# Two thirds of a modulation product moved from TensorE to GpSimd in a hybrid decoder block on one Trainium2 core

## The chip, the core and the metric

The kernel runs on one core of a Trainium2 chip. The core has five engines with a queue of instructions each: PE (TensorE, matrix products into PSUM), DVE (VectorE), ACT (ScalarE), POOL (GpSimd) and SP (SyncE, which only issues DMA transfers here). Engines wait for one another by semaphores. The metric is the device time of one execution in microseconds (us); lower is better. All tensors are float32.

## What is computed

One layer of a decoder block on 512 tokens of width 1024. A vector `c` gives six rows of 1024 numbers that shift, scale and gate the two halves of the layer. Cut to what matters:

```python
ada = silu(c) @ w_ada + b_ada                 # w_ada: 1024 x 6144
shift1, scale1, gate1, shift2, scale2, gate2 = split(ada, 6)
u = rms_norm(h) * (1 + scale1) + shift1
u_ssm, q, k, v, q_idx, k_idx, w_idx, g_ssm, g_attn = split(u @ w_in)
y_ssm  = s5_mixer(u_ssm)                      # state-space scan in four rounds
y_attn = dsa_attention(q, k, v, q_idx, k_idx, w_idx)   # each query sees its 128 best keys
mixed = sigmoid(g_ssm) * (y_ssm @ w_proj_ssm) + sigmoid(g_attn) * (y_attn @ w_proj_attn)
h = h + gate1 * (mixed @ w_out)
u2 = rms_norm(h) * (1 + scale2) + shift2
h = h + gate2 * moe_ffn(u2)                   # 64 experts, 8 per token
```

Only shift1 and scale1 (part 0 of `ada`, 2048 numbers) are wanted early. Part 1 (gate1, shift2) and part 2 (scale2, gate2) are wanted only behind `mixed @ w_out`.

## The kernel before

The program is written out by hand, one instruction list for each engine. Its stages in order of time are: the norm and the projections; four rounds of the state-space scan, interleaved with the index scores of the sparse attention (115 to 211 us); the projection of q (211 to 239); the attention of four blocks of 128 queries (241 to 365); the GLU (`("glu", m)`), the two output projections (`("pa", d)`, `("ps", d)`) with the last four gate projections between them (365 to 462); `mixed @ w_out` (`("out", t, n)`); routing; and from some 570 us on the experts, whose weights stream in to the end.

The modulation product on TensorE is cut into twelve pieces of 2 MB. Piece n (`ada_piece`, L1649 to L1662) multiplies `silu(c)`, held in `csil`, with two k-rows of 2048 columns of `w_ada`. Its eight products write four column groups of bank 5, so that four run side by side (row L1660 of a timeline). Pieces 0 to 3 are part 0, at the start. Pieces 4 to 6 stand in front of scan rounds 0 to 2 (`s5_apply`), piece 7 behind the projection of q, and pieces 8 to 11 in the attention, as steps `("A", n)` of `steps_of_attention`. After four pieces DVE adds the bias (`ada_row`, L1136) and SP sends the four rows through a DRAM buffer and back as rows broadcast to all partitions (`rows_of_part`, L491 and L496).

`steps_of_attention` is the order of TensorE's work in the attention: N are logits by query, M a mask turned, X maxima turned, L logits by key (L1843, L1847), V values (L1857), F a filler: one projection of a gate from `GATE_FILLS`, eight products of 128x512 (L1641). DVE has an order of its own: `top_k` (L1223, L1224: rounds of MAX8 and MATCH_REPLACE8), `mask(i)` (L1255, a TENSOR_SCALAR, and L1256, a TENSOR_TENSOR, with all operands in SBUF), `largest` (L1265, L1267), `spread` (L1273), `masked` (L1286), `attended` (L1292, L1293). In front of `mask(1)` stands a TENSOR_SCALAR of 4x4 (L1295). Behind the GLU four TENSOR_TENSORs (L1333) with both inputs in SBUF make `y2T`, and the second product of the output projections waits for them (`y2_ok`).

Groups of products take turns in five PSUM banks; a group begins when the one five places ahead has been taken out. The weights of this part come through three slots of 2 MB of the tile `ring` (`stream_items`, `STREAM_SLOT`), loaded by SP in a fixed order; a slot is refilled when its last reader is done. GpSimd builds the scan's tables (`s5_tables`, L677, L751, L758, L767) up to 187 us, writes masks at 214 to 217 us, and is then idle until 484 us.

## Time and profile before

| what | us |
|---|---|
| median of 3 runs (lowest, highest) | 1207.03 (1206.59, 1209.61) |
| span of the profiled execution | 1204.7 |
| PE busy | 1121.7 (93%) |
| DVE busy | 525.7 (44%) |
| POOL busy | 234.2 (19%) |
| ACT busy | 180.6 (15%) |

The profiled execution's own time is its span of 1204.7 us, plus the little that lies around it: the median of the runs is 2.3 us above the span. A line of a timeline gives start, length, engine, source line, operation, output and inputs, the count of merged instructions and, in brackets, how long the engine had been idle and who released it. A float32 product of 128x512 appears as two records.

### The profile page before, as it was taken

How to read it: one execution, taken by the hardware profiler on the slowest of the kernel's cores; microseconds unless marked ns; L12 is line 12 of the kernel's file. 1: busy time of each engine (PE TensorE's matmuls, PEld its weight loads, DVE VectorE, ACT ScalarE, POOL GpSimd, SP SyncE). 2: the span in 40 equal slices, each digit the busy share in tenths (PEclk: the TensorE clock that was granted, in tenths of full speed). 3: DMA queues.
4: the chain of work that ended last, by engine and by line, in shares of the span. 5: the costliest groups of instructions: out<-in, count | busy, mean ns of one | idle time of the engine just before them, and what ended most of it. 6: DMA issues, size and time to landing. Idle time of an engine off the chain costs nothing.

```text
span 1204.7 us, 14773 instructions
## 1 busy us (share of the span) xinstructions
PE 1121.7 (93%) x5570; PEld 492.9 (41%) x5571; DVE 525.7 (44%) x1143; ACT 180.6 (15%) x385; POOL 234.2 (19%) x245
## 2 busy tenths in 40 slices
PE   4799899989999999999899999999998999997967
PEld 1345456443333444444333443444443343343322
DVE  0296766987833113446523233333333233232236
ACT  6212323240223000120000000000000000000001
POOL 6866492000000000020011111111111111111100
PEclk9999988999999999999999999999999999998989
DMA  9860530450341322027899999999999999998678
GB/s 343 219 208 24 179 108 16 157 210 31 140 175 51 124 88 70 39 76 291 350 407 423 415 418 415 410 420 419 418 421 406 406 420 391 412 387 365 251 304 334
DMA packets 87032, 323.45 MB, mean 268 GB/s; under 512 B 29400, under 2 KB 32472, under 8 KB 57264
## 3 DMA queue, kind: packets, MB, share of 16 engines
q1 hardware_dynamic: 67072, 282.93, 59.4%
q0 software_dynamic: 13488, 36.23, 7.7%
q10 hardware_dynamic: 6400, 3.33, 1.1%
q8 instruction: 45, 0.74, 0.2%
q14 instruction: 27, 0.22, 0.1%
HBM read 305.53 MB, written 28.33 MB: 277 GB/s over the span
## 4 chain that ended last, share of the span: by engine, by line
PE 62%; DMA 23%; DVE 10%; issue 2%; SPq 2%; ACT 1%; ACTq 0%; POOL 0%; DVEq 0%; POOLq 0%
PE ps L1641 18%; PE ps L2025 12%; PE ps L2054 5%; DMA ring<-in_w_exp_up 5%; DMA XT<-u_rows,idx 5%; PE ps L1900 5%; PE ps L1992 5%; PE ps L1614 4%; DMA ADA<-in_w_exp_down 3%; DMA ring<-in_w_exp_down 3%; PE ps L1761 2%; DMA XT<-expert_rows 2%; PE ps L2036 2%; DMA ADA<-in_w_exp_up 2%; DMA ring<-in_w_ada 2%
## 5 line engine op out<-in xcount | busy, mean ns | idle before, releaser
L2025 PE MATMUL ps<-ring,XT 128*32 128x512 f32 (+1 forms) x1152 | 218.2, 606 | 10.8 <-DMA ADA<-in_w_exp_up 6.5
L1641 PE MATMUL ps<-uTs,ring 128*128 128x512 f32 (+1 forms) x416 | 185.5, 602 | 1.3 <-DVE sm L1267 1.3
L1473 DVE TENSOR_TENSOR uTs<-uTs,ps 128x256 f32<-128x256 f32 x44 | 18.5, 421 | 256.1 <-ACT uTs L1083 256.1
L1641 PEld LDWEIGHTS ps<-uTs,ring 128*128 128x128 f32 (+1 forms) x416 | 77.9, 191 | 100.6 <-issue 100.1
L822 POOL DMA_INDIRECT XT<-u_rows,idx x45 | 45.8, 1019 | 360.8 <-DVE idx L1462 342.1
L2054 PE MATMUL ps<-ring,uTs 128*32 128x512 f32 (+1 forms) x576 | 109.1, 596 | 3.9 <-DVE uTs L1477 2.3
L1521 DVE SCALAR_TENSOR_TENSOR uTs<-ps,gat,ADA 128x512 f32<-128x512 f32 x88 | 62.0, 746 | 113.8 <-PE ps L2054 79.2
L2025 PEld LDWEIGHTS ps<-ring,XT 128*32 128x32 f32 (+1 forms) x1152 | 63.5, 120 | 115.6 <-issue 112.7
L1083 ACT ACTIVATE uTs<-ps 128x256 f32<-128x256 f32 x44 | 16.9, 385 | 479.5 <-PE ps L2025 332.0
L2025 PE MATMUL ps<-ADA,XT 128*32 128x512 f32 (+1 forms) x320 | 87.7, 604 | 0.0
L1992 PE MATMUL ps<-ring,XT 128*128 128x512 f32 x192 | 84.4, 592 | 0.0
L828 POOL DMA_INDIRECT expert_rows<-uTs,adx x44 | 44.8, 1019 | 147.0 <-DVE uTs L1521 147.0
L1614 PEld LDWEIGHTS ps<-ident,XT 128*128 128x128 f32 x400 | 48.7, 187 | 43.7 <-DMA XT<-u_rows,idx 31.4
L1614 PE MATMUL ps<-ident,XT 128*128 128x128 f32 x400 | 56.3, 284 | 6.6 <-DMA XT<-u_rows,idx 4.0
L796 POOL DMA_DIRECT2D u_rows<-XT x4 | 2.4, 612 | 308.7 <-DVE XT L1358 308.7
L1900 PE MATMUL ps<-ring,UB 128*128 128x512 f32 x128 | 55.7, 593 | 0.0
L1992 PEld LDWEIGHTS ps<-ring,XT 128*128 128x128 f32 x192 | 35.7, 191 | 40.2 <-issue 40.2
L677 POOL TENSOR_TENSOR ring<-ring 128x512 f32<-128x512 f32 (+4 forms) x31 | 41.0, 1324 | 43.0 <-ACT UB L972 25.2
L2054 PEld LDWEIGHTS ps<-ring,uTs 128*32 128x32 f32 (+1 forms) x576 | 30.1, 118 | 45.4 <-issue 44.0
L2036 PE MATMUL ps<-ring,uTs 128*128 128x512 f32 x96 | 44.3, 604 | 0.0
L2054 PE MATMUL ps<-ADA,uTs 128*32 128x512 f32 (+1 forms) x160 | 43.6, 596 | 0.0
L1641 PE MATMUL ps<-XT,ring 128*128 128x512 f32 x96 | 42.9, 594 | 0.6 <-DVE XT L1333 0.6
(356 smaller groups left out, 1380.3 us busy)
## 6 DMA issues: line engine op xcount, KB each, us to landing
ring<-in_w_exp_gate SPq DMA_DIRECT2D x52, 1024.0 KB, 14.7
ring<-in_w_exp_up SPq DMA_DIRECT2D x52, 1024.0 KB, 21.6
ring<-in_w_exp_down SPq DMA_DIRECT2D x52, 1024.0 KB, 23.5
ring<-in_w_ada SPq DMA_DIRECT2D x12, 2048.0 KB, 11.5
ring<-in_w_in SPq DMA_DIRECT2D x7, 2048.0 KB, 8.8
ADA<-in_w_exp_gate SPq DMA_DIRECT2D x12, 1024.0 KB, 16.1
ADA<-in_w_exp_up SPq DMA_DIRECT2D x12, 1024.0 KB, 22.7
ADA<-in_w_exp_down SPq DMA_DIRECT2D x12, 1024.0 KB, 24.3
```

The source lines that it names most:

```text
L677: link(E.tensor_tensor(o, x, y, op))
L822: E.indirect_dma_start(xg[par], None, U2D, bass.IndirectOffsetOnAxis(idx[:, col:col + 1], 0), bounds_check=SEQ - 1, oob_is_err=False).then ...
L828: E.indirect_dma_start(YD, bass.IndirectOffsetOnAxis(adx[:, col:col + 1], 0), y, None, bounds_check=SEQ * EK - 1, oob_is_err=False).then_i ...
L1521: ins = V.scalar_tensor_tensor(ye[par][:, c], ps[6 + n][:, :], gat[:, col:col + 1], GATE2[:, c], ALU.mult, ALU.mult)
L1614: return nc.tensor.transpose(o, i, ident[0:k, 0:k])
L1641: ins = mm(b[0:rows_, 0:cols], l, r, start=(k == 0), stop=(k == len(chunks) - 1))
L1761: ins = mm(b[:, :], uT[:, k, P * t:P * (t + 1)], w[:, k], start=(k == 0), stop=(k == KD - 1))
L1900: ins = mm(b[:, :], mixT[:, k, P * t:P * (t + 1)], w[n][:, k], start=(k == 0), stop=(k == KD - 1))
L1992: ins = mm(a3(ps[0][:, :], 2), xgT[par][:, k], wgu[r][:, k], start=(k == 0), stop=(k == KD - 1))
L2025: ins = mm(a3(ps[0][c, :], 2), xgT[par][:, k, c], wgu[r][:, k], start=(k == 0), stop=(k == KD - 1))
L2036: ins = mm(ps[6 + n][:, :], hTe[:, k], a3(wdn[r], 2)[:, k, 512 * n:512 * (n + 1)], start=(k == 0), stop=(k == 1))
L2054: ins = mm(ps[6 + n][c, :], hTe[:, k, c], a3(wdn[r], 2)[:, k, 512 * n:512 * (n + 1)], start=(k == 0), stop=(k == 1))
```

## The change

Pieces 4 to 11 are gone from TensorE and from SP's stream. GpSimd does parts 1 and 2 itself: it waits until the last scan has rotated, loads `w_ada` in 16 pieces of 1 MB (128x2048) from its own queue into two halves of the tile `H`, multiplies each by its column of `csil` and adds it to a sum of 128x2048 in `ADA`. The first piece of a part is one multiplication, the other seven are two operations. It then issues the reload of `x` into `H`, which SP issued before. TensorE adds up the 128 partitions of each sum with four products against ones (`ada_reduce`), part 1 after the second of the last four gate projections and part 2 after the fourth. DVE's two bias additions move behind columns 3 and 7 of the mixing, and SP's `rows_of_part` to behind the loads of `w_out`. The slots of the stream are dealt out in turn. In the attention three fillers are split in two halves of four products: `("f", i)` is the first half and stands where a piece of the modulation stood, `("F", i)` is then the second.

```diff
-    o = [("N", 0, 0, 1), ("N", 1, 0, 2), ("M", 0), ("M", 1), ("F", 0), ("X", 0), ("X", 1), ("A", 8)]
-    o += [("L", 0, 0), ("L", 1, 0), ("L", 1, 1), ("F", 1), ("V", 0, 0), ("N", 2, 0, 2), ("M", 2), ("F", 2), ("N", 2, 2, 4)]
+    o = [("N", 0, 0, 1), ("N", 1, 0, 2), ("M", 0), ("M", 1), ("F", 0), ("X", 0), ("X", 1), ("f", 1)]
+    o += [("L", 0, 0), ("F", 1), ("L", 1, 0), ("L", 1, 1), ("V", 0, 0), ("N", 2, 0, 2), ("M", 2), ("F", 2), ("N", 2, 2, 4)]
...
-    o += [("A", 10), ("A", 11), ("L", 3, 0), ("L", 3, 1), ("F", 7), ("V", 3, 0), ("L", 3, 2), ("V", 3, 1), ("L", 3, 3)]
+    o += [("f", 7), ("L", 3, 0), ("F", 7), ("L", 3, 1), ("V", 3, 0), ("L", 3, 2), ("V", 3, 1), ("L", 3, 3)]
...
+    o = [("A", n) for n in range(4)] + [("ssm", 0), ("misc", 0), ("qi", 0), ("gs", 0), ("q", 0), ("ga", 0), ("gs", 1)]
+    o += [("glu", 0), ("pp", 0), ("ga", 1), ("pp", 1), ("out", 0), ("out", 1), ("sh", 0), ("shd", 0)]
...
+STREAM_SLOT = [(n + 2) % 3 for n in range(len(ITEMS))]
...
+        part_sum = [None, ADA[:, 2048:4096], ADA[:, 4096:6144]]
+        ada_piece_of = [Hw[:, 0:2048], Hw[:, 2048:4096]]
...
                 load(g)
-                if g == ("ga", 1):
-                    rows_of_part(2)
+                if g[0] == "out":
+                    rows_of_part(1 + g[1])
...
+            def load_piece(n):
+
+                pool.dma_start(ada_piece_of[n % 2], wada_k[:, n % KD, 2048 * (1 + n // KD):2048 * (2 + n // KD)]).then_inc(piece_in[n % 2], 16)
+
+            pool.wait_ge(S["rotated"], NQ)
+            for n in range(2):
+                load_piece(n)
+            for n in range(2 * KD):
+                b, part, k = n % 2, 1 + n // KD, n % KD
+                pool.wait_ge(piece_in[b], 16 * (n // 2 + 1))
+                if k == 0:
+                    last = E.tensor_scalar(part_sum[part], ada_piece_of[b], csil[:, 0:1], None, ALU.mult)
+                else:
+                    link(E.tensor_scalar(ada_piece_of[b], ada_piece_of[b], csil[:, k:k + 1], None, ALU.mult))
+                    last = E.tensor_tensor(part_sum[part], part_sum[part], ada_piece_of[b], ALU.add)
+                last.then_inc(S["ada_added"], 1)
+                pool.wait_ge(S["ada_added"], n + 1)
+                if n + 2 < 2 * KD:
+                    load_piece(n + 2)
+            pool.dma_start(H[:], a["x"][0].rearrange("(t p) d -> p t d", p=P)).then_inc(S["x_again"], 16)
...
+                if d == 3:
+                    ada_row(1)
+            ada_row(2)
...
+            def ada_reduce(part):
+
+                pe.wait_ge(S["ada_row"], part)
+                pe.wait_ge(S["ada_added"], KD * part)
+                for q in range(4):
+                    ins = mm(ps[5][32 * q:32 * (q + 1), :], ones[:, 0:32], part_sum[part][:, 512 * q:512 * (q + 1)], start=True, stop=True)
                 ins.then_inc(S["ada_sum"], 1)
...
             def s5_apply(q):
-                if 1 <= q < 3:
-                    ada_piece(4 + q)
...
                     projection_t(name, 4 * half + d, w, P * d)
-
-            ada_piece(4)
+                    if d == 1:
+                        ada_reduce(1)
+                ada_reduce(2)
...
-            ada_piece(7)
...
+                elif kind == "f":
+                    fill(early(GATE_FILLS[i]), i, 0, KD // 2)
+                    half_filled.append(i)
                 else:
-                    name, d = GATE_FILLS[i]
-                    projection_t(name, d, a3(arrived(pe, (name, d // 4)), 8), P * (d % 4))
+                    end(fill(begin(GATE_FILLS[i]), i, KD // 2 if i in half_filled else 0, KD))
```

Lines shift: in the changed kernel a filler is L1890, a logit by key L1866 and L1870, the values L1880, the maximum of a bank L1282, `mask` L1272 and L1273, the 4x4 operation L1312.

GpSimd's queue from its last masks on, before (the next thing is the transfer of `u2`):

```order
L785 IOTA ring 128x384
L785 IOTA ring 128x512
L796 DMA u_rows<-XT 128x1024 x4
L800 DMA UB<-in_router_bias 128x64
L801 IOTA UB 128x192
```

and in the changed kernel, where the pattern of its last three rows goes on through 16 pieces:

```order
L782 IOTA ring 128x384
L782 IOTA ring 128x512
L793 DMA H<-in_w_ada 128x2048 x2
L802 TENSOR_SCALAR ADA<-H,sm 128x2048
L793 DMA H<-in_w_ada 128x2048
L804 TENSOR_SCALAR H<-H,sm 128x2048
L805 TENSOR_TENSOR ADA<-ADA,H 128x2048
```

What moved: 16 multiplications and 14 additions of 128x2048 now stand in a stretch in which GpSimd had nothing.

TensorE at the start of the attention, from the turned masks of blocks 0 and 1 on, before:

```order
L1614 MATMUL ps<-ident,ring 128x128 x3
L1641 MATMUL ps<-uTs,ring 128x512 x8
L1614 MATMUL ps<-ident,sm 4x128 x4
L1660 MATMUL ps<-ring,sm 32x512 x8
L1843 MATMUL ps<-XT,kT 128x512 x2
L1847 MATMUL ps<-GB,ones 128x512 x2
L1843 MATMUL ps<-XT,kT 128x512 x2
L1847 MATMUL ps<-GB,ones 128x512 x2
L1843 MATMUL ps<-XT,kT 128x512 x2
L1847 MATMUL ps<-GB,ones 128x512 x2
L1641 MATMUL ps<-uTs,ring 128x512 x8
L1857 MATMUL ps<-ring,vw 64x512 x2
```

and in the changed kernel:

```order
L1632 MATMUL ps<-ident,ring 128x128 x3
L1890 MATMUL ps<-uTs,ring 128x512 x8
L1632 MATMUL ps<-ident,sm 4x128 x4
L1890 MATMUL ps<-uTs,ring 128x512 x4
L1866 MATMUL ps<-XT,kT 128x512 x2
L1870 MATMUL ps<-GB,ones 128x512 x2
L1890 MATMUL ps<-uTs,ring 128x512 x4
L1866 MATMUL ps<-XT,kT 128x512 x2
L1870 MATMUL ps<-GB,ones 128x512 x2
L1866 MATMUL ps<-XT,kT 128x512 x2
L1870 MATMUL ps<-GB,ones 128x512 x2
L1880 MATMUL ps<-ring,vw 64x512 x2
```

What moved: piece 8 is gone, the second filler is cut in two and stands around the first logits by key, and nothing is left between the last of these and the values.

DVE where the second top-k ends and the masks begin, before:

```order
L1224 MATCH_REPLACE score<-sm,score 128x384
L1136 TENSOR_TENSOR ADA<-ADA,ps 128x512
L1295 TENSOR_SCALAR sm<-ident 4x4
L1255 TENSOR_SCALAR score<-score 128x256
L1256 TENSOR_TENSOR ring<-ring,score 128x256
L1265 TENSOR_TENSOR ps<-ps,ring 128x512
```

and in the changed kernel:

```order
L1242 MATCH_REPLACE score<-sm,score 128x384
L1312 TENSOR_SCALAR sm<-ident 4x4
L1272 TENSOR_SCALAR score<-score 128x256
L1273 TENSOR_TENSOR ring<-ring,score 128x256
L1282 TENSOR_TENSOR ps<-ps,ring 128x512
```

What moved: only the bias addition is gone from here.

## Rows read from the trace of the kernel before

**Rows 1.** Busy time by stage: start:end, length, PE PEld DVE ACT POOL, granted clock, DMA

```profile
115.00:211.00 96.00, 89.48 (x637) 53.70 (x638) 64.24 (x110) 29.23 (x70) 46.98 (x33) 0.89 0.33 103
240.00:345.00 105.00, 98.96 (x410) 40.64 (x404) 80.89 (x128) 24.00 (x68) 0.00 (x0) 0.98 0.32 120
```

**Rows 2.** Timeline of DVE in the attention: masks and waits for TensorE

```profile
241.92 0.29 DVE L1255 TENSOR_SCALAR score<-score 128x256 f32<-128x256 f32 x1
...
244.49 0.70 DVE L1265 TENSOR_TENSOR ps<-ps,ring 128x512 f32<-128x512 f32 x1 [1.82 <-PE ps L1814]
...
265.16 0.36 DVE L1255 TENSOR_SCALAR score<-score 128x384 f32<-128x384 f32 x1
...
278.77 0.57 DVE L1265 TENSOR_TENSOR ps<-ps,ring 128x384 f32<-128x384 f32 x1 [8.52 <-PE ps L1814]
...
315.71 0.69 DVE L1256 TENSOR_TENSOR ring<-ring,score 128x512 f32<-128x512 f32 x1
```

**Rows 3.** Timeline of PE in the attention: the second filler, the last turned mask

```profile
268.90 7.13 PE L1641 MATMUL ps<-uTs,ring 128*128 128x512 f32 x16
...
318.33 0.66 PE L1614 MATMUL ps<-ident,ring 128*128 128x128 f32 x4
```

**Rows 4.** Timeline of DVE: y2T behind the GLU

```profile
379.24 3.88 DVE L1333 TENSOR_TENSOR XT<-XT,ring 128x512 f32<-128x512 f32 x4 [9.91 <-PE ps L1641]
```

**Rows 5.** Timeline of PE: start, us, instruction; pieces 5, 6, 7 and waits

```profile
131.97 0.44 PE L1728 MATMUL ps<-ring 128*64 128x128 f32 x4 [1.93 <-DMA ring<-ADA]
...
141.73 3.20 PE L1660 MATMUL ps<-ring,sm 128*32 128x512 f32 x16
144.86 2.00 PE L1707 MATMUL ps<-ring 128*128 128x64 f32 x16
...
167.63 3.64 PE L1660 MATMUL ps<-ring,sm 128*32 128x512 f32 x16
...
195.23 3.67 PE L1707 MATMUL ps<-ring 128*128 128x64 f32 x16
...
239.04 1.92 PE L1660 MATMUL ps<-ring,sm 128*32 128x512 f32 x16
```

**Rows 6.** Timeline of SP's transfers: the loads of pieces 5 and 6

```profile
117.30 0.89 SPq L465 DMA_DIRECT2D ring<-in_w_ada  x2
```

**Rows 7.** GpSimd by line and form: count, busy us, mean ns, idle before

```profile
L751 POOL TENSOR_TENSOR ring<-ring 128x1024 f32<-128x1024 f32 x2 | 4.8, 2381 | 0.2
...
L796 POOL DMA_DIRECT2D u_rows<-XT x4 | 2.4, 612 | 308.7 <-DVE XT L1358 308.7
...
L712 POOL TENSOR_SCALAR ring<-ring,sm 128x288 f32<-128x288 f32 x1 | 1.0, 1004 | 0.1
...
L440 POOL TENSOR_SCALAR score<-score 128x288 f32<-128x288 f32 x1 | 0.4, 434 | 0.1
...
L711 POOL TENSOR_SCALAR score<-score,sm 128x32 f32<-128x32 f32 x1 | 0.4, 376 | 0.1
```

**Rows 8.** Timeline of GpSimd: its last masks

```profile
215.37 1.26 POOL L785 IOTA ring<- 128x256 f32 x3
```

**Rows 9.** DMA issues: count, KB each, median us from issue to landing

```profile
ring<-in_ssm_w_glu SPq DMA_DIRECT2D x1, 1024.0 KB, 5.6
```

**Rows 10.** Timeline of DVE beside a busy (76, 146) and an idle (126) GpSimd

```profile
76.38 1.48 DVE L444 TENSOR_TENSOR ring<-ring,H 128x512 f32<-128x512 f32 x1
...
126.30 0.69 DVE L444 TENSOR_TENSOR ring<-ring,H 128x512 f32<-128x512 f32 x1
...
146.97 0.69 DVE L1183 TENSOR_TENSOR XT<-ps,H 128x512 f32<-128x512 f32 x1 [0.34 <-PE ps L1707]
```

**Rows 11.** Timeline of DVE: the wait ahead of the first output tile

```profile
469.41 0.69 DVE L1353 TENSOR_TENSOR ADA<-ps,ADA 128x512 f32<-128x512 f32 x1 [4.29 <-PE ps L1900]
```

**Rows 12.** Timelines of DVE and of GpSimd at the start of the program

```profile
18.36 0.16 DVE L1146 TENSOR_TENSOR sm<-sm 128x4 f32<-128x4 f32 x1
...
17.88 0.94 POOL L443 TENSOR_SCALAR ring<-score 128x288 f32<-128x288 f32 x1
```

More of the change, by code:

```diff
@@ L240, in build @@
         vwT = ADA[0:72, 0:512]
[L241 removed]
+        ada_rows = [ADA[:, 2048:2560], ADA[:, 6144:6656], ADA[:, 6656:7168]]
         scT64 = ADA[0:NE, 1024:1536]
@@ L312, in build @@
         S = {}
-        for n in """x_in c_in b_in norm_in lam_in ct_in bt_in dt_in dsk_in bglu_in bias_in consts
-                c_silu dt_exp angles sines squares u_tile ada_sum ada_row ada_out ada_in pool_turn u_perm inverse root empties ov_em b_ok ba_ok ca_ok w2_ok phase_args phases zeros place_ok sums_ok scan_zero g1_in rstd_ok modulation u_ok_v u_ok_s gates_ok toeplitz
+        for n in """x_in x_again c_in norm_in lam_in ct_in bt_in dt_in dsk_in bglu_in bias_in consts
+                c_silu ada_added dt_exp angles sines squares u_tile ada_sum ada_row ada_out ada_in pool_turn u_perm inverse root empties ov_em b_ok ba_ok ca_ok w2_ok phase_args phases zeros place_ok sums_ok scan_zero g1_in rstd_ok modulation u_ok_v u_ok_s gates_ok toeplitz
                 u_rows u_chunks rotated relu_done causal dist max_zero minus_ok mask_ok prob av_done y_att y2_ok mixed h_out
-                u2_tile u2_rows masks chosen ranked weighed ids_ok slots shared hbase heads
+                u2_tile u2_rows masks chosen ranked weighed ids_ok slots
                 group_done out_scalar out_vector vector_o scalar_o pool_o
@@ L324, in build @@
         gathered = [ctx.enter_context(nc.semaphore(f"gathered{n}")) for n in range(2)]
+        piece_in = [ctx.enter_context(nc.semaphore(f"ada_piece_in{n}")) for n in range(2)]
         b_in = [ctx.enter_context(nc.semaphore(f"b_in{n}")) for n in range(3)]
@@ L1134, in ada_row @@
                 dve.wait_ge(b_in[part], 64)
-                dve.wait_ge(S["ada_sum"], 4 * (part + 1))
+                dve.wait_ge(S["ada_sum"], 4 + part)
                 V.tensor_tensor(ada_rows[part], ada_rows[part], ps[5][:, :], ALU.add).then_inc(S["ada_row"], 1)
@@ L1654, in ada_piece @@
                     pe.wait_ge(S["c_silu"], 1)
-                elif j == 0:
-                    pe.wait_ge(S["ada_row"], part)
                 for k in range(2):
@@ L1858, in values, with fill @@
                 ins.then_inc(S["av_done"], 1)
+            half_filled = []
+            def fill(b, i, k0, k1):
+                name, d = GATE_FILLS[i]
+                w = a3(arrived(pe, (name, d // 4)), 8)
+                for k in range(k0, k1):
+                    ins = mm(b[:, :], w[:, k, P * (d % 4):P * (d % 4 + 1)], uT[:, k], start=(k == 0), stop=(k == KD - 1))
+                return ins
             for step in steps_of_attention():
```

21 lines of the change are left out of this document (4 added, 17 removed).

## The prediction

> **What bounds the kernel now.** I read the table of stages first, then the chain of waits, then the timelines of TensorE and DVE side by side. The experts from 570 us on only shift with what lies ahead of them. In the scan rounds, 115 to 211 us, TensorE is busy for 89.5 of 96 us at a granted clock of 0.89, and in the attention for 99.0 of 105 us while DVE is busy for 80.9 and GpSimd not at all [rows 1]. That looks like a TensorE bound with GpSimd free. But the chain of waits runs through DVE for most of 244 to 324 us: DVE waits 1.82 us at 244 for its first logits, and 8.52 us at 278 for TensorE, which was on a filler; between 278.8 and 327.5 it never waits [rows 2, 3]. So the attention has stretches of both bounds: TensorE up to the first logits, DVE to 270, a filler on TensorE to 278, then DVE. Behind the GLU, DVE's four operations for y2T end at 383.1 and TensorE waits for them [rows 4].
>
> **Scan rounds: minus 6.9.** Piece 4 is hidden today: the products that follow its round wait until 131.97 for a transfer [rows 5]. That transfer was in line behind two loads of pieces, 4 MB, issued at 117.3 [rows 6]; the changed stream has one load of 2 MB there, so both causes go and this point moves to where TensorE is ready, 128.1 (the piece's 1.9 earlier than its 130.0), a gain of 3.8. Pieces 5 and 6 take 3.20 and 3.64 us, not 1.92 as piece 7 does, since TensorE had idled among the index scores and stands at its lower clock [rows 5]. Without them the scan's first products inherit that clock, as they do at 195 where no piece stands in front: 3.67 us instead of 2.00 [rows 5]. Net, piece 5 gives 3.2 - 1.7 - 0.2 = 1.3 and piece 6, with the same loss, 1.8. Sum 6.9 at the end of round 3. Bounds: 4.1, if the clock is lost longer, and 7.8, if GpSimd's tables become the limit instead. Piece 7 stands alone on TensorE: 1.9 more, 8.8 at the first logits. DVE's two top-k start 6.9 earlier and it then has 1.0 us in hand (its bias addition and wait there, 1.3, are gone too).
>
> **What GpSimd takes.** An addition of 128x2048 is twice the 2.38 us of 128x1024 less a fixed 0.2: 4.55. A multiplication by a column has its form in two rows: 0.376 us for 32 numbers and 1.004 for 288, so 2.45 ns a number and 5.3 us for 2048 [rows 7]. With 0.1 behind each and 0.6 to issue a load, a piece is 10.7; the two first pieces cost 6.1 each, the last two 10.0: 2 x 6.1 + 12 x 10.7 + 2 x 10.0 = 160.5. It starts when the masks are written, 216.6 - 6.9 = 209.7 [rows 8], plus 1.2 for two issues and 5.6 for 1 MB to land [rows 9], some 216. End: 376.5, and with some 3 us lost to DVE in between, 379.5. The sums are wanted by TensorE at about 420 and 434: 40 us of cover. A piece lands in 5.6 us and has over 10.
>
> **What GpSimd does to DVE.** A DVE operation with both inputs in SBUF took 1.48 us while GpSimd worked and 0.69 while it was idle; one with an input in PSUM took 0.69 in the middle of GpSimd's products [rows 10]. A pair that arrives in a multiplication (half the time) waits half of it and the whole addition, 7.2; one that arrives in an addition waits 2.3 and slips into the gap of 0.8 in which the next load is issued. Mean 5; bounds 0 and 9.9, the two in full.
>
> Mask 1: 5.0 less the 1.0 in hand: the 8.8 shrink to 4.8. Mask 2: the filler that kept TensorE to 276 is now half gone ahead of it. TensorE has its half filler from 254.8, the first logits by key, the other half to 263.5 and two banks to 265.5. DVE's mask ends at 265.16 - 4.8 + 0.95 + 5.0 = 266.3 and frees the next bank at 266.9, where it was 266.98 before. From there to the values there were 9.0 us with the whole filler [rows 3]; now 2.0. So the next logits come at 270.7 instead of 277.8: minus 7.1, and the wait costs little, because it takes the place of the 8.52 in which DVE idled [rows 2]. Mask 3: DVE runs without a gap from there, 7.1 early plus 5.0 of wait: it ends at 316.4 - 2.1 = 314.3, and TensorE, which would be ready 9.0 early (piece 9's 1.9 too), turns the mask at 314.4 instead of 318.33 [rows 2, 3]: minus 3.9. Piece 9 so gives nothing. The first half of the last filler stands for pieces 10 and 11 (3.57 for 3.64), and its second half of 3.57 instead of 7.13 saves 2.4, the rest being lost to exponentials that come too late for the last values. The attention ends 6.3 early. Without any contention the same steps give 16.4.
>
> y2T starts at 379.24 - 6.3 = 372.9, and GpSimd has its last multiplication until 374.8 and its last addition until 379.5. The first operation waits for the one, the second for the other, the other two follow: ready at 382.0 instead of 383.1. Of 6.3 there remain 1.1. GpSimd's end decides here: whatever the attention wins, y2T is not ready before about 2.5 us behind it, unless four waits are through earlier.
>
> The two reductions are half a piece of 1.92 each: plus 1.9 on a TensorE that has no idle time there. In the output stage DVE waits 4.29 us for its first tile at 469.4 [rows 11]; the rows of part 2 now leave only behind the last mixing and land 8 to 13 us later (4.3 us of broadcast after the write), some 5 to 9 late, but TensorE needs the first turned tile only at 503, and DVE has 4.8 us free per tile. Cost nothing; bound 3. The reload of `x` starts at 380 and is wanted at 470.
>
> Sum: -1.1 + 1.9 = +0.8 on the profiled 1204.7, 1205.5 us; the median lies 2.3 above the span: 1207.9, say **1208**.
>
> **Rivals.** *A (faster): a multiplication on GpSimd does not hold DVE up.* The row for it: an addition of two SBUF inputs took its ordinary 0.16 us in the middle of a multiplication of 0.94 us [rows 12]. Against: it is four numbers wide, and 288 numbers may have been read ahead. Then a mask waits only for additions, 1.1 on average: the first is covered, the next logits come 12.1 early, mask 3 takes back 1.1, the attention ends 15.2 early, y2T meets one addition, 2.3 on average: -15.2 + 2.3 + 1.9 = -11: 1196. The Trainium skill's page SBUF — State Buffer, section Who interferes with whom, says the opposite of this row: the pair of ports is locked for the whole instruction of whoever comes first. By that rule the forecast stands, by the row rival A; the page also speaks against the change as such.
>
> *B (faster): the multiplication is cheaper.* With two operations in one instruction the row is 0.434 us for 288 numbers [rows 7]; at that pace, 1.5 ns a number, 2048 take 3.1, and if 0.2 of it is fixed, 1.9. A piece is 7.3, GpSimd ends at 326, and y2T is free. A mask waits 2.9: -8.8 + 1.9 = -6.9 at the logits, -10.3 behind the fillers, -7.4 behind mask 3, -9.8 at the end, +1.9: -8: 1199. The Trainium skill's GPSIMD Engine Reference, section Engine selection, calls one-input operations roughly line-rate, which would be this case; the row of the right form says 2.45 ns.
>
> *C (slower): GpSimd ends late and y2T pays in full.* The point is 381 us: each us behind it is lost. If the multiplication scales by its 288-number row as a whole, 2048/288 x 1.004 = 7.1 us, GpSimd ends at 379.5 + 16 x 1.8 = 408. Each of the four operations then waits, 3 + 3 x 5.9 = 21 us: -6.3 + 21 + 1.9 = +16: 1223.
>
> *D (slower): top-k waits as well.* Some 150 operations, one for each of GpSimd's 30: DVE would stand still until GpSimd is done, over 100 us. *E: the late rows of part 2 or the reload hold up the output stage*, +3 to +6: 1212. *F: the waits fall into gaps*: up to -14: 1194.
>
> **How the numbers follow.** Forecast 0.46, from -4 to +8 as phases fall; A 0.21; B 0.10; C 0.14; D 0.02; E 0.04; F 0.03. A measurement can tell 0.3%, 3.6 us. Faster by more: 0.06 of the forecast's, 0.20 of A, 0.08 of B, 0.02 of F: 0.36. Slower: 0.13, and C, D, E: 0.32. Within: 0.32. The range takes in A and most of C: 1194 to 1221; the forecast's own is 1204 to 1216.
>
> **What would show it.** In the changed profile: multiplications of 5.3 and additions of 4.55 us on GpSimd, their last at 379; L1272 and L1273 of several us each where the operation itself is 0.3 to 0.7; DVE's L1282 at 279 starting near 271.7; L1333's successor at 373 lasting 9 us; the scan's last products 6.9 early. Wrong if the masks cost nothing (A), if GpSimd is done by 330 (B) or after 385 (C).

## The result, and the profile after

The changed kernel takes 1214.99 us (median of 4 runs, 1214.20 to 1218.33), the kernel before 1207.12 us on the same chip (4 runs, 1206.59 to 1209.61): ratio 1.0070, 95% interval 1.0055 to 1.0084. It is slower by 7.9 us. The profiled execution of the changed kernel was its longest, with a span of 1216.6 us against 1204.7, so the traces differ by 11.9 us where the medians differ by 7.9. The stages below are read from these two traces and so overstate the loss by some 3 us (10.9 to the last turned tile of the output).

The stages first, as in [rows 1] (start:end, length, busy PE, PEld, DVE, ACT, POOL, granted clock, DMA):

```profile
115.00:211.00 96.00, 92.09 (x599) 59.35 (x598) 70.10 (x120) 31.25 (x78) 46.90 (x33) 0.84 0.18 48
240.00:345.00 105.00, 90.03 (x288) 36.82 (x287) 87.02 (x123) 20.98 (x64) 100.28 (x30) 0.90 0.36 128
```

In the attention TensorE has lost four pieces and is busy for 90.0 instead of 99.0 us, at a granted clock of 0.90 instead of 0.98. The stage is not shorter: TensorE now idles and slows down where it worked before. GpSimd is busy for 100 of the 105 us. Its lines by group (count, busy us, mean ns, idle before), and its last instructions in the timeline:

```profile
L804 POOL TENSOR_SCALAR H<-H,sm 128x2048 f32<-128x2048 f32 x14 | 76.2, 5443 | 1.2 <-DMA H<-in_w_ada 0.6
L805 POOL TENSOR_TENSOR ADA<-ADA,H 128x2048 f32<-128x2048 f32 x14 | 63.4, 4528 | 1.2
```

The end of its timeline:

```profile
374.95 5.44 POOL L804 TENSOR_SCALAR H<-H,sm 128x2048 f32<-128x2048 f32 x1
380.48 4.50 POOL L805 TENSOR_TENSOR ADA<-ADA,H 128x2048 f32<-128x2048 f32 x1
385.28 0.83 POOL L810 DMA_DIRECT2D H<-in_x  x1 [0.30 <-POOL ADA L805]
```

GpSimd ends at 385.0. What it does to DVE is best seen at mask 1. DVE's timeline there:

```profile
237.46 4.96 DVE L1312 TENSOR_SCALAR sm<-ident 4x4 f32<-4x4 f32 x1
242.46 0.29 DVE L1272 TENSOR_SCALAR score<-score 128x256 f32<-128x256 f32 x1
242.78 4.61 DVE L1273 TENSOR_TENSOR ring<-ring,score 128x256 f32<-128x256 f32 x1
247.43 0.70 DVE L1282 TENSOR_TENSOR ps<-ps,ring 128x512 f32<-128x512 f32 x1
```

GpSimd's timeline beside it:

```profile
236.95 5.45 POOL L804 TENSOR_SCALAR H<-H,sm 128x2048 f32<-128x2048 f32 x1
242.48 4.63 POOL L805 TENSOR_TENSOR ADA<-ADA,H 128x2048 f32<-128x2048 f32 x1
```

GpSimd's multiplication ends at 242.40, and DVE's operation on 16 numbers ends at 242.42. The next DVE operation fits into the gap of 0.08 us in front of the addition. The third meets the addition and ends 0.28 us behind it. Three operations that take 0.88 us by themselves took 9.93. The other waits, in DVE's timeline:

```profile
310.90 1.29 DVE L1303 TENSOR_TENSOR ring<-ps,ring 128x512 f32<-128x512 f32 x2 [2.39 <-PE ps L1870]
...
318.16 2.05 DVE L1272 TENSOR_SCALAR score<-score 128x512 f32<-128x512 f32 x1
...
382.63 6.06 DVE L1349 TENSOR_TENSOR XT<-XT,ring 128x512 f32<-128x512 f32 x4 [9.90 <-PE ps L1659]
...
483.51 1.23 DVE L1364 SCALAR_TENSOR_TENSOR ADA<-ADA,GB 128x1024 f32<-128x1024 f32 x1 [7.98 <-DMA ADA<-modulation_rows]
```

TensorE's timeline:

```profile
249.00 2.08 PE L1837 MATMUL ps<-kT,XT 64*128 64x256 f32 x8 [7.09 <-DVE sm L1284]
...
253.28 9.59 PE L1890 MATMUL ps<-uTs,ring 128*128 128x512 f32 x16 [0.71 <-DVE sm L1284]
...
321.81 2.08 PE L1837 MATMUL ps<-kT,XT 64*128 64x512 f32 x4 [6.37 <-DVE ring L1303]
...
388.74 6.70 PE L1659 MATMUL ps<-XT,ring 128*128 128x512 f32 x8 [2.79 <-DVE XT L1349]
```

TensorE idles 7.09 us at mask 1 and 6.37 at mask 3, and what follows runs slower: the eight products at 388.74 take 6.70 us at a granted clock of 0.54, where the same eight take 3.70 in the kernel before and 3.70 at a granted clock of 1.00 in e2 and e12 (labels of the next table). The wait of 7.98 us for the broadcast rows at 483 costs nothing: the distance from the fifth mixing to the last turned tile of the output is unchanged (next table, last column), and so is that to the first (61.6 us in both).

**A ledger by stage.** The program passes the same marks in every kernel of this study, so each trace can be cut at them. The columns are differences of starts, in us, from one profiled execution each: first products of scan round 0 (a time, not a length); four rounds; projection of q, with piece 7; turned y to the first whole filler (filler 0); from there to the last `values`; to DVE's first multiplication of the mixing; to its fifth; to the last turned tile of the output. The medians leave out three slow executions: 1666.73 and 1931.08 us of e3, and 2306.39 us of e9.

| kernel | start | rounds | q | to filler 0 | attention | y2T | gates | output | median |
|---|---|---|---|---|---|---|---|---|---|
| before | 131.97 | 79.41 | 29.51 | 9.54 | 112.83 | 23.65 | 54.93 | 85.17 | 1207.12 |
| changed | 128.21 | 80.57 | 27.66 | 16.84 | 113.37 | 28.83 | 57.32 | 85.17 | 1214.99 |
| e1_fill_only | 129.38 | 80.67 | 27.66 | 10.45 | 110.26 | 23.64 | 57.32 | 85.18 | |
| e2_f4_whole | 129.16 | 80.93 | 27.66 | 17.23 | 113.21 | 25.96 | 57.32 | 85.18 | 1215.15 |
| e3_small_ops | 128.69 | 79.76 | 27.66 | 10.45 | 110.25 | 25.67 | 57.32 | 85.17 | 1208.78 |
| e4_after_mask1 | 126.77 | 79.75 | 27.66 | 10.44 | 120.00 | 33.33 | 57.32 | 85.17 | 1221.90 |
| e5_idle_pieces | 130.06 | 84.48 | 27.66 | 17.01 | 113.28 | 25.97 | 57.32 | 85.17 | 1218.72 |
| e6_no_split | 130.12 | 80.63 | 27.67 | 17.31 | 111.26 | 30.44 | 57.32 | 85.17 | 1217.56 |
| e7_small_f4 | 128.92 | 80.89 | 27.66 | 10.45 | 107.63 | 24.32 | 57.32 | 85.17 | 1201.62 |
| e8_busy_waits | 129.86 | 80.98 | 27.66 | 17.51 | 115.44 | 25.18 | 57.32 | 85.17 | 1217.01 |
| e9_small256_f4 | 126.94 | 79.71 | 27.66 | 10.44 | 107.62 | 27.29 | 57.32 | 85.17 | 1203.77 |
| e10_before_splits | 133.75 | 80.65 | 29.52 | 9.45 | 111.43 | 23.65 | 54.93 | 85.18 | 1208.98 |
| e11_small_whole | 128.88 | 81.05 | 27.66 | 10.45 | 112.93 | 29.33 | 57.32 | 85.17 | 1210.09 |
| e12_small_f4_again | 127.83 | 79.91 | 27.67 | 10.44 | 107.62 | 24.18 | 57.33 | 85.17 | 1202.68 |

The start and the rounds differ from one execution to another though the work is the same: 126.77 to 130.12 us and 79.71 to 81.05 us in the eleven traces without pieces in the rounds. Differences below some 1.5 us in these two columns say nothing.

### The profile page after: what moved, and what is told of

Its sections match the earlier page's. It is cut to its first block, busy times and chain, and to the rows that moved or that the text cites. A ratio compares the mean times of both kernels' runs of the same rounds, so it can differ in the third digit from the quotient of the medians.

```text
span 1216.6 us, 14590 instructions
## 1 busy us (share of the span) xinstructions
PE 1125.7 (93%) x5458; PEld 499.3 (41%) x5459; DVE 542.8 (45%) x1143; ACT 180.7 (15%) x385; POOL 393.8 (32%) x292
## 4 chain that ended last, share of the span: by engine, by line
PE 64%; DMA 20%; DVE 10%; issue 2%; SPq 2%; ACT 1%; POOL 0%; DVEq 0%; POOLq 0%
PE ps L1659 14%; PE ps L2058 12%; PE ps L2087 6%; DMA XT<-u_rows,idx 6%; DMA ring<-in_w_exp_up 5%; PE ps L1890 5%; PE ps L1632 5%; PE ps L1933 5%; PE ps L2025 4%; DMA ring<-in_w_exp_down 3%; PE ps L1783 2%; DMA XT<-expert_rows 2%; DMA ring<-in_w_ada 2%; DMA ADA<-in_w_exp_up 2%; DVE score L1242 2%
## 5 line engine op out<-in xcount | busy, mean ns | idle before, releaser
L1659 PE MATMUL ps<-uTs,ring 128*128 128x512 f32 (+1 forms) x288 | 130.1, 610 | 0.0
L1659 PEld LDWEIGHTS ps<-uTs,ring 128*128 128x128 f32 (+1 forms) x288 | 54.7, 193 | 68.8 <-issue 68.2
L804 POOL TENSOR_SCALAR H<-H,sm 128x2048 f32<-128x2048 f32 x14 | 76.2, 5443 | 1.2 <-DMA H<-in_w_ada 0.6
L805 POOL TENSOR_TENSOR ADA<-ADA,H 128x2048 f32<-128x2048 f32 x14 | 63.4, 4528 | 1.2
L1890 PE MATMUL ps<-uTs,ring 128*128 128x512 f32 x128 | 60.1, 620 | 1.1 <-DVE sm L1284 0.7
L1659 PE MATMUL ps<-XT,ring 128*128 128x512 f32 x96 | 45.9, 628 | 2.8 <-DVE XT L1349 2.8
```

The costliest lines, as they stand in the source:

```text
L804: link(E.tensor_scalar(ada_piece_of[b], ada_piece_of[b], csil[:, k:k + 1], None, ALU.mult))
L805: last = E.tensor_tensor(part_sum[part], part_sum[part], ada_piece_of[b], ALU.add)
L1659: ins = mm(b[0:rows_, 0:cols], l, r, start=(k == 0), stop=(k == len(chunks) - 1))
L1890: ins = mm(b[:, :], w[:, k, P * (d % 4):P * (d % 4 + 1)], uT[:, k], start=(k == 0), stop=(k == KD - 1))
```

## The experiments

Theory 1 is that the loss is DVE waiting for whole GpSimd instructions, at mask 1, mask 3 and y2T. Theory 2 is about the split fillers, theory 3 about the scan rounds, theory 4 about the clock behind a stall. Each ratio is to runs of the kernel before on the same chip.

### Fills in place of arithmetic

```diff
-                    link(E.tensor_scalar(ada_piece_of[b], ada_piece_of[b], csil[:, k:k + 1], None, ALU.mult))
-                    last = E.tensor_tensor(part_sum[part], part_sum[part], ada_piece_of[b], ALU.add)
+                    link(E.memset(ada_piece_of[b], 1.0))
+                    last = E.memset(part_sum[part], 1.0)
```

> The changed kernel with each multiplication and each addition of GpSimd replaced by a fill of the same 128x2048 tile with ones: no tile is read. The loads, the two reductions and the split projections stay; the sums of parts two and three are left out, so the modulation is not the reference's. Theory 1 (the loss is VectorE waiting for whole GpSimd instructions, at mask 1, mask 3 and y2T, and the low TensorE clock that follows each stall): if a fill doesn't hold VectorE, the mask 1 pair takes 1 us instead of 10, TensorE's wait of 7.1 us ahead of the first half batch of logits falls below 1, y2T takes 3.9 instead of 6.1, and the time is 1200 to 1206. What is left against the kernel before is then -4.5 at yT, +2.4 for the second half of projection 4, -3.4 for projection 7 and +2.3 for the reductions. Rival (the loss comes with the moved instructions and the 1 MB transfers, not with GpSimd's work): 1213 to 1217, as the changed kernel.

The whole time of e1, 1529 us, tells nothing: the modulation is another one, so routing and experts see other data, which I had not thought of. Up to the routing the trace can be read. Its DVE timeline at mask 1:

```profile
238.72 0.53 DVE L1312 TENSOR_SCALAR sm<-ident 4x4 f32<-4x4 f32 x1
239.28 1.95 DVE L1272 TENSOR_SCALAR score<-score 128x256 f32<-128x256 f32 x1
241.27 0.43 DVE L1273 TENSOR_TENSOR ring<-ring,score 128x256 f32<-128x256 f32 x1
```

The fill of GpSimd beside it:

```profile
239.29 1.80 POOL L805 MEMSET ADA<- 128x2048 f32 x1
```

A fill holds DVE's TENSOR_SCALAR too (1.95 instead of 0.29), but it lasts 1.8 us and not 5. The TENSOR_TENSOR of mask 2, with both inputs in SBUF, ran inside a fill and took its ordinary 0.56 us:

```profile
263.54 0.56 DVE L1273 TENSOR_TENSOR ring<-ring,score 128x384 f32<-128x384 f32 x1
```

GpSimd's fill beside it:

```profile
263.35 1.90 POOL L805 MEMSET ADA<- 128x2048 f32 x1
```

In the ledger the last turned tile comes 13.4 us earlier than in the changed kernel and 2.5 us earlier than in the kernel before. So the loads, the moved instructions and the reductions are not what made the change slow: GpSimd's long instructions are. The rival fell. Whether their length or their reading counts, e1 alone can't tell, since a fill is shorter and reads nothing; the next run changes the length alone.

### Shorter GpSimd instructions

```diff
+                    for c in range(0, 2048, 512):
+                        last = E.tensor_tensor(part_sum[part][:, c:c + 512], part_sum[part][:, c:c + 512],
+                                               ada_piece_of[b][:, c:c + 512], ALU.add)
-                    last = E.tensor_tensor(part_sum[part], part_sum[part], ada_piece_of[b], ALU.add)
```

The two multiplications are cut in the same way.

> The changed kernel with each GpSimd operation of 128x2048 cut into four of 128x512, issued one behind the other with one wait behind the fourth. Theory 1 (VectorE waits for the GpSimd instruction that is under way, and gets its turn between two): each waiting VectorE operation waits 1.4 us at most, mask 1 with the 4x4 in front of it 1.5 to 4 instead of 10 us, the first logits come 5 to 8 us earlier and the time is 1202 to 1209. Rival (VectorE waits until GpSimd's queue of four has run out): the waits stay near 5 us and the time is 1214 to 1218. A cost that both share: GpSimd's piece may grow from 10.98 us by 6 fixed costs of some 0.1 us each, so that it ends at 390 to 400 instead of 385.

e3: 1208.78 us (7 runs, 1204.44 to 1211.30), ratio 1.0022 (1.0010 to 1.0034) to the kernel before, 6.2 us below the changed kernel. DVE's timeline at mask 1:

```profile
237.25 0.80 DVE L1316 TENSOR_SCALAR sm<-ident 4x4 f32<-4x4 f32 x1
238.09 0.30 DVE L1276 TENSOR_SCALAR score<-score 128x256 f32<-128x256 f32 x1
238.42 0.42 DVE L1277 TENSOR_TENSOR ring<-ring,score 128x256 f32<-128x256 f32 x1
```

GpSimd's groups (count, busy us, mean ns, idle before):

```profile
L806 POOL TENSOR_SCALAR H<-H,sm 128x512 f32<-128x512 f32 x56 | 87.3, 1572 | 0.7
L809 POOL TENSOR_TENSOR ADA<-ADA,H 128x512 f32<-128x512 f32 x56 | 72.3, 1321 | 1.2
```

DVE gets its turn between two instructions of the queue, though GpSimd waits for nothing there: the rival fell. Mask 1 costs 1.5 instead of 9.9 us, and the stretch to filler 0 falls from 16.84 to 10.45, the value that it has with no GpSimd work at all (e4). The price: four multiplications take 6.3 us where one took 5.4. This shows theory 1.

### GpSimd starts behind mask 1

```diff
+            pool.wait_ge(S["mask_ok"], 1)
             for n in range(2 * KD):
```

> The changed kernel with one wait more on GpSimd: its first multiplication waits until mask 1 is written (its first two loads are issued as before). Theory 1: mask 1 takes 1 us, TensorE doesn't wait 7.1 us ahead of the first half batch of logits and keeps its clock, and projection 0 ends 9 to 11 us earlier than in the changed kernel. GpSimd then ends at 405 to 415 instead of 385, still ahead of the reductions at some 420 to 430; y2T and the mixing of the first four projections meet its operations, which may cost 0 to 5. Time 1205 to 1211. Rival (what mask 1 lost is not what set the end, the later stalls are): 1213 to 1217.

e4: 1221.90 us, ratio 1.0130 (1.0115 to 1.0144): slower still, outside both expectations. Mask 1 is free, as foreseen, and DVE pays elsewhere. Its timeline:

```profile
259.44 4.53 DVE L1273 TENSOR_SCALAR score<-score 128x384 f32<-128x384 f32 x1
...
309.74 4.63 DVE L1273 TENSOR_SCALAR score<-score 128x512 f32<-128x512 f32 x1
314.41 4.86 DVE L1274 TENSOR_TENSOR ring<-ring,score 128x512 f32<-128x512 f32 x1
...
380.59 12.01 DVE L1350 TENSOR_TENSOR XT<-XT,ring 128x512 f32<-128x512 f32 x4 [9.91 <-PE ps L1660]
```

TensorE's timeline behind mask 3:

```profile
320.14 2.08 PE L1838 MATMUL ps<-kT,XT 64*128 64x512 f32 x4 [13.12 <-DVE ring L1304]
```

Of the changed kernel's exposed operations, mask 2 and mask 3 had met GpSimd near the end of an instruction (0.8 and 1.6 us of wait). Here the phase is another, mask 2 waits 4.2 and mask 3 8.4, TensorE stands for 13.1 us, and y2T takes 12.0 us, since GpSimd now works until 402.4 and all four operations meet it. A phase moved is not a wait removed.

### Filler 4 in one piece

```diff
-("X", 2), ("f", 4), ("L", 2, 0), ("F", 4), ("L", 2, 1), ("V", 2, 0)
+("X", 2), ("L", 2, 0), ("L", 2, 1), ("F", 4), ("V", 2, 0)
```

> The changed kernel with gate projection 4 in one piece again, in its place of before (behind both logit pairs of query tile 2); projections 1 and 7 stay split. Theory 2 (its second half between the two logit pairs made VectorE wait 2.39 us at 310.90 and cost about that much): the wait at the second masked pair of tile 2 falls below 0.5, mask 3 comes 2 to 2.5 us earlier and the time is 1212 to 1213.5. Rival (the 2.4 us come back as a longer wait for the maxima of tile 2, or ahead of mask 3 behind GpSimd): 1214.5 to 1216, no change.

e2: 1215.15 us, ratio 1.0078 (1.0064 to 1.0091): no gain, as the rival said. The wait of 2.39 us is gone, and mask 3 has grown from 2.05 to 4.70 in DVE's timeline:

```profile
317.21 4.70 DVE L1272 TENSOR_SCALAR score<-score 128x512 f32<-128x512 f32 x1
321.94 0.69 DVE L1273 TENSOR_TENSOR ring<-ring,score 128x512 f32<-128x512 f32 x1
```

This alone doesn't refute theory 2, since the long instruction takes back what the order gives. The next run has both edits.

> The kernel with GpSimd's operations cut into four of 128x512, and projection 4 in one piece again. Theory (with the waits for GpSimd small, mask 3 is written at once, so the 2.4 us that VectorE waited at the second masked pair of tile 2 are gained on the path): mask 3 and the product behind it 2 to 2.5 us earlier than in the kernel with small operations alone (312.8 becomes 310.3 to 310.8), and the time 2 to 2.5 us below it, 1206 to 1208.5, at or just under the kernel before in spite of the two reductions. Rival (the other bound of that stretch, TensorE's projections, keeps the end where it is): less than 1 us below it, 1209 to 1210.5.

e7: 1201.62 us (7 runs, 1197.33 to 1203.10), ratio 0.9944 (0.9925 to 0.9964): faster than both kernels (0.6% below the kernel before), and outside both expectations. The attention is 2.6 us shorter than with small instructions alone (107.63 against 110.25), which is the price of that split. The stage of y2T gives 1.4 more in these two traces. The median fell by more, 7.2 us; the rest I can't place in a stage. Run again:

> The kernel with GpSimd's operations of 128x512 and projection 4 whole, run again beside the three others: 1200 to 1203.5, a ratio of 0.993 to 0.997 to the kernel before if the gain is one of the kernel, and about 1 if it was one of that chip and hour.

e12: 1202.68 us, ratio 0.9959 (0.9943 to 0.9974): the gain is the kernel's. What is left of the waits, in its timeline of DVE at mask 3:

```profile
307.48 0.58 DVE L1276 TENSOR_SCALAR score<-score 128x512 f32<-128x512 f32 x1
308.09 1.64 DVE L1277 TENSOR_TENSOR ring<-ring,score 128x512 f32<-128x512 f32 x1
```

The same timeline at y2T:

```profile
369.45 4.42 DVE L1353 TENSOR_TENSOR XT<-XT,ring 128x512 f32<-128x512 f32 x4 [9.91 <-PE ps L1663]
```

Cut once more, into eight of 128x256:

> As the kernel with operations of 128x512 and projection 4 whole, but cut into eight of 128x256. From the cut so far (an operation of 2048 numbers a partition 5.45 and 4.55 us, four of 512 together 6.2 and 4.95 us, so 0.1 to 0.25 us for each cut) a piece would take 13.0 to 13.7 us and GpSimd end at 427 to 438 instead of 407. Theory 1 (the wait of a VectorE operation is at most one GpSimd instruction): mask waits below 0.8 us each, but the second reduction, due at about 424 us, waits for GpSimd by 3 to 12 us: 1203 to 1212. Rival (nothing waits there, and the shorter waits are a gain): 1199.5 to 1201.5.

e9: 1203.77 us, ratio 0.9979 (0.9964 to 0.9995). A piece takes 12.9 us without the issue of its load, GpSimd ends at 427.3 (5.50 us for eight additions, 7.21 for eight multiplications), and the second reduction starts at 428.8, so nothing waits for it, and this part of theory 1's forecast failed. But no mask got cheaper (the stretches to filler 0 and of the attention are the same to 0.01 us), and y2T took 27.3 instead of 24.2 us, with TensorE at a granted clock of 0.67 behind a wait of 2.55 us. Its interval and that of 128x512 overlap; 256 is no gain.

### What the splits and the offload are worth apart

> The changed kernel with all three split projections whole again, in their places of before. Theory 2b (the split of 7 earned 2.4 to 3.4 us by filling TensorE's wait for the spread maxima of tile 3, the split of 1 some 1, and that of 4 cost 2.4): against the kernel with only projection 4 whole the end of the attention comes 2.4 to 4.5 us later; against the changed kernel the time is 1215 to 1218. Rival (a half projection in a wait only moves the wait, as with projection 4): within 1 us of the changed kernel and of the one with projection 4 whole. The phase at which mask 1, mask 3 and y2T meet GpSimd's operations moves the whole time by up to 5 us either way in both theories; the interval from the first product behind mask 3 to the end of the attention is what tells them apart.

e6: 1217.56 us, ratio 1.0077 (1.0053 to 1.0101). The whole time can't tell: its attention took 111.26 us, less than the changed kernel's 113.37, but mask 3 happened to meet no GpSimd instruction at all (0.43 and 0.69 us). The interval that was named can: from the turned mask 3 to the last `values` e6 took 42.10 us and e2 42.67, so the split of 7 did not earn 2.4 us or more, and theory 2b fell for it. With small instructions the same question can be put without the chance at mask 3; and the kernel before can be given the splits alone. Against e12, which has projection 4 whole already, the edit of e11 is:

```diff
-("X", 1), ("f", 1)] ... ("L", 0, 0), ("F", 1), ("L", 1, 0), ("L", 1, 1)
+("X", 1)] ... ("L", 0, 0), ("L", 1, 0), ("L", 1, 1), ("F", 1)
-("f", 7), ("L", 3, 0), ("F", 7), ("L", 3, 1), ("V", 3, 0)
+("L", 3, 0), ("L", 3, 1), ("F", 7), ("V", 3, 0)
```

> The change with GpSimd's operations of 128x512 and all three split projections whole, in their places of before. Theory 2c: with the pieces gone from the attention, the waits that they filled stand open, and the splits of 1 and 7 are worth 3 to 4 us there: 1204.5 to 1206.5 against 1201.6 with the two splits; from the start of projection 0 to the end of the attention 110.5 to 111.5 us instead of 107.6. Rival (the splits are worth nothing, the offload all): 1201 to 1202.5.

> The kernel before with projections 1 and 7 split as in the change, and nothing else: all pieces stay on TensorE in their places, GpSimd has no part in it. Theory 2c (a half projection in a wait gains only where the wait isn't filled already; the pieces 8, 10 and 11 fill these two): 1206.5 to 1208, no change. Rival (the splits by themselves gain what they gained in the change, some 3 us): 1203 to 1205, and then the two changes are worth having apart.

The splits without the offload (e10): 1208.98 us, ratio 1.0009 (0.9997 to 1.0021), no change. The offload without the splits (e11): 1210.09 us, ratio 1.0014 (1.0002 to 1.0026), no gain either. Both together (e12): 0.9959, 7.4 us below the offload alone. In the ledger the attention takes 112.8 us before, 111.4 with splits, 112.9 with the offload and 107.6 with both. Nearly all of the 5.3 us between the last two lies ahead of the second logits by query (DVE's first maximum of 128x384 comes 30.2 us behind the start of filler 0 in e11 and 25.2 in e12), where the split of 1 stands; from the turned mask 3 on, where that of 7 stands, e11 took 42.10 us and e12 41.56. The stage of y2T differs by 5.2 us more, and that is not shown to be the splits' doing: its four operations met GpSimd at another phase (6.95 us in e11, 4.42 in e12), and the eight products behind took 6.32 us at a granted clock of 0.57 and 3.70 at 1.00. So the attention's 5.3 us are what the splits are worth beside the offload, and the 7.4 of the whole time hold some of that chance too. The reason stands in the trace of the offload without splits, where TensorE waits for the spread maxima of tile 1:

```profile
261.47 2.08 PE L1874 MATMUL ps<-GB,ones 64*128 64x512 f32 x4 [4.80 <-DVE GB L1294]
```

There piece 8 used to stand. The pieces in the attention were not work in TensorE's way; they filled its waits for DVE (piece 8 by the row above; for pieces 9 to 11 it is the sum of the stage that shows it). Taking them out shortens nothing until something useful takes their place. The sizes missed my expectation (112.9, not 110.5 to 111.5, and 1210.1, not 1204.5 to 1206.5), the order did not.

### The scan rounds

```diff
             def s5_apply(q):
+                if 1 <= q < 3:
+                    idle_piece()
                 taken(pe, ("bT", q, 1))
```

Here `idle_piece` is the same eight products of four column groups on data at hand, read by nobody.

> The changed kernel with a dummy piece put back where pieces 5 and 6 stood in the scan rounds: the same eight products of four column groups into bank 5, on data that is there (no load, nothing reads the result). Theory 3 (taking the two pieces out freed TensorE time that the scan rounds gave back through the clock, so that they were worth 1 us at most and not the 3.1 us of the prediction): the scan rounds end 0 to 1 us later than in the changed kernel (208.8 becomes 208.8 to 210), the granted clock of 115 to 211 us rises from 0.84 towards 0.89, and the whole time stays within 1.5 us of 1215. Rival (each piece is its full 3.2 to 3.7 us of the path, and the missing gain was lost elsewhere in the rounds): the rounds end 6 to 7 us later, at 215, and the time rises to 1219 to 1222.

e5: 1218.72 us (7 runs, 1212.95 to 1225.47), ratio 1.0090 (1.0058 to 1.0122), an interval that takes in the changed kernel's, so the whole time can't tell. The two dummies, 3.64 us each, made the rounds 84.48 us long, 4.0 more than the mean of 80.4 of the eleven traces that run the rounds with no piece in them (79.7 to 81.1). Neither theory gave that number. But the kernel before and e10, with real pieces 5 and 6 in the rounds, take 79.41 and 80.65. The two stretches between the `y` products of rounds 0, 1 and 2, in which pieces 5 and 6 stand, of the kernel before (columns as in the stages above):

```profile
131.97:157.66 25.69, 23.08 (x176) 13.84 (x177) 16.35 (x25) 8.70 (x23) 19.44 (x13) 0.93 0.33 94
157.66:184.20 26.54, 25.35 (x177) 14.66 (x176) 16.52 (x23) 8.52 (x21) 24.10 (x17) 0.87 0.28 91
```

Of the changed kernel:

```profile
128.21:154.40 26.19, 24.26 (x161) 16.88 (x160) 20.48 (x29) 8.69 (x23) 19.94 (x13) 0.80 0.07 12
154.40:181.16 26.76, 25.58 (x161) 16.52 (x160) 17.01 (x23) 8.62 (x21) 23.75 (x17) 0.81 0.07 12
```

Of the kernel with dummies:

```profile
130.06:156.78 26.72, 24.78 (x177) 14.88 (x176) 20.01 (x29) 8.71 (x23) 20.46 (x13) 0.87 0.07 12
156.78:186.99 30.21, 29.02 (x177) 17.02 (x177) 18.23 (x23) 8.63 (x21) 26.11 (x20) 0.77 0.07 11
```

With real pieces the granted clock was 0.93 and 0.87, without them 0.80 and 0.81: what the products gave, the clock took. TensorE's timeline shows where. Behind piece 6, in the kernel before:

```profile
171.20 2.21 PE L1707 MATMUL ps<-ring 128*128 128x64 f32 x16
173.33 1.15 PE L1713 MATMUL ps<-ring 128*64 128x64 f32 x32
174.41 7.13 PE L1641 MATMUL ps<-uTs,ring 128*128 128x512 f32 x16
```

In the changed kernel, without it:

```profile
164.35 3.67 PE L1729 MATMUL ps<-ring 128*128 128x64 f32 x16
167.96 1.98 PE L1735 MATMUL ps<-ring 128*64 128x64 f32 x32
169.87 8.64 PE L1659 MATMUL ps<-uTs,ring 128*128 128x512 f32 x16
```

To the turned tile behind these groups it is 10.18 us at a granted clock of 0.98 with the piece and 13.99 at 0.69 without: 3.8 us lost for 3.6 gained. At piece 5 it is 9.98 (1.00) and 13.45 (0.72): 3.5 lost for 3.1. Of the dummies the first cost 0.5 us and left the clock at 0.87; the second cost 3.5 at a clock of 0.77, since the same groups behind it took 13.85 us at 0.70, as without a piece. So pieces 5 and 6 gained nothing in this change, and why a dummy in the second place didn't do what piece 6 does there stays open.

### Dummies where TensorE stalls

> The changed kernel with dummy pieces (eight products of four column groups into bank 5, read by nobody) on TensorE where it stood idle for VectorE: two ahead of the second half batch of logits of tile 1 (idle 7.1 us), two ahead of the first logits of tile 3 (idle 6.4 us), one ahead of the first product that needs y2T (idle 2.8 us, then 6.7 us at the low clock where 3.7 were usual). Theory 4 (a stall costs twice: the wait, and the low clock of the work behind it): projection 0 takes 8.5 to 8.8 us instead of 9.6, the product behind y2T 3.7 to 4.2 instead of 6.7, the granted clock of 240 to 345 us rises from 0.90, and the time falls by 2.5 to 4.5 us to 1210.5 to 1212.5. Rival (the low clock there doesn't come from the idle stretch, or the dummies are longer than the waits): 1214 to 1218, no gain or a loss of up to 3 us.

e8: 1217.01 us, ratio 1.0078 (1.0057 to 1.0098): no gain. In front of the logits of tile 1, two dummies of 1.8 us each left 4.18 us idle, and the logits behind still took 2.08 us instead of 1.14; the attention got 2.1 us longer. Ahead of the logits of tile 3 it was the same: 4.24 us idle, then 2.08. The granted clock of 240 to 345 us was 0.92. At y2T the dummy did what was meant, in TensorE's timeline:

```profile
390.69 1.92 PE L1728 MATMUL ps<-uTs,sm 128*32 128x512 f32 x16
392.89 3.70 PE L1659 MATMUL ps<-XT,ring 128*128 128x512 f32 x8 [0.28 <-DVE XT L1349]
```

Yet e2, with no dummy, waited 2.93 us in the same place and its products behind took 3.70 as well (the changed kernel waited 2.79 and then took 6.70). A wait of that size brings the low clock in one execution and not in another, and theory 4 as a recipe fell.

## Why the prediction was right or wrong

The time, 1215.0, lies within the range of 1194 to 1221, near the upper end of the forecast's own 1204 to 1216, and 7 us above the forecast of 1208; no change was forecast, and the side that came, slower, had 0.32. The forecast's own mechanism is what happened, and rivals A, B, D, E and F did not; of C only the start came, GpSimd's end behind 381 (385.0, at the very bound that was set for C). By steps, changes against the kernel before, measured in the two profiled executions:

| step | predicted | measured |
|---|---|---|
| piece 4 and its transfer | -3.8 | -3.8 |
| pieces 5 and 6 | -3.1 | +1.2 |
| piece 7 | -1.9 | -1.9 |
| mask 1, to filler 0 | +4.0 | +7.3 |
| attention behind it | -1.5 | +0.5 |
| y2T | +5.2 | +5.2 |
| reductions | +1.9 | +2.4 |
| output stage | 0 | 0.0 |
| sum | +0.8 | +10.9 |

The profiled execution of the changed kernel was its slowest, so 3 of the 10.1 us between the two sums are not in the medians, where the forecast missed by 7.1.

**Right.** Piece 4 was hidden and its transfer was the cost: in all twelve traces that have no piece 4 the first products start at 126.8 to 130.1, against 132.0 and 133.8 with it (means 128.7 and 132.9; that the two profiled executions give just -3.8 is luck). Piece 7 was alone on TensorE. The late rows of part 2 cost nothing, though DVE waited 7.98 us for them where [rows 11] had 4.29. GpSimd's prices were right to 0.15 us (5.45 and 4.53), its start was 3.6 late (219.6) and its work took 165.4 us for 163.5, so that it ended at 385.0 and not at 379.5. The start was late because the rounds had not become shorter: the masks were written at 214.0, not at 209.7. Top-k didn't wait: MAX8 of 128x512 takes 0.69 us beside a working GpSimd (289.47, inside the addition at 286.54 to 291.07). And DVE waits for whole instructions, multiplications too. That was the step on which rival A hung; Why the addition of 128x4 in [rows 12] got past an operation of 288 numbers, where one on 4x4 waited 4.96 us here, no run shows. The Trainium skill's rule in SBUF — State Buffer, section Who interferes with whom, that whoever starts first holds the ports for the whole instruction, is what the trace shows (9.93 us for 0.88 us of work); its further rule, that a GpSimd instruction which only writes doesn't hold a DVE operation with two inputs in SBUF, agrees with one row of e1: 0.56 us inside a fill, as without one. The operation that waited there was a TENSOR_SCALAR.

**Pieces 5 and 6.** The step charged the clock at one place, the 1.7 us behind each piece. In the trace the next two groups were slower too (1.98 for 1.15 and 8.64 for 7.13 behind piece 6), 3.5 and 3.8 us in all, and the whole gain went. My lower bound for this step left them some 0.3 us. The +1.2 of the table is no sign that less work takes longer: the rounds took 79.4 and 80.7 us in the two traces with the pieces and 79.7 to 81.1 in the eleven without. What is shown is that the gain of 3.1 did not come.

**Mask 1.** I took a mean of 5.0 over two operations of `mask`. There are three exposed operations in a row, L1295 ahead of them, and I had listed it and then left it out of the mean. With three, the first catches the multiplication and the third the addition: 9.0 us of waits (4.96 + 0.29 + 4.61 less their own 0.88), of which 2.6 were hidden (16.84 against 10.44 in e4, where mask 1 is free, leaves 6.4). The rest of 7.3 is 0.9 that has nothing to do with GpSimd: with piece 7 gone TensorE waits 1.17 us for ACT's y, in every changed kernel (10.45 against 9.54). From filler 0 on the sum was right as far as the second logits by query: DVE's L1282 with 128x384 came 25.9 us behind it, forecast 26.1, before 28.3. But filler 0 started at 253.3 and not at 245.6, so the sign that I gave for it failed: 279.19, not 271.7.

**Attention.** The split of filler 4 was taken as a free move. It put 3.6 us of products between two logit pairs that DVE was waiting for, 2.39 us at 310.90 and 2.6 in the ledger. The wait at mask 3 (1.6) was less than the 5.0 that I had put there. With small waits and without that split the stage gives -5.2 (e7).

**y2T.** The sum is right and its parts are not. DVE's waits there were 2.2 us and not 5.2, since it came late enough (382.6) to meet only the end of the last addition; 3.0 more is TensorE near its lower level (granted clock 0.54) behind the stall, a term that I did not have. The sum is chance: the same stage took 26.0 in e2 and e5 and 30.4 in e6.

What is left open: why a dummy in the place of piece 6 does not keep the clock up as the piece does; why a stall of some 3 us is followed by the low clock in one execution and not in another; and some 1 us of the 11.9 behind the turned tile, in stages that do the same work.
